# Two tiles of the TensorE array at a time for the small products of a hybrid recurrent decoder

## The diff under test

The products of the sample states (`XT` and those into `A_out`) go sample by sample with the two heads in turn, not head by head. The masked sample values `VMB` are laid out as 64 rows by 512 columns and no more as 32 by 1024: samples 0 to 3 on partitions 0 to 31, samples 4 to 7 on partitions 32 to 63, for which ScalarE copies the 32 rows of sample keys and values twice. Each half of the sample key-value product uses its own 32 rows. The two rank products `zw` and `za` use 64 rows each and no longer 128 with half the weights zero; they are issued in turn, after both banks are free.

```diff
-        ATT, KTK, SS, VMB, OSB, OSQ = ({n: carve(w) for n in "BC"} for w in (TOK, 5 * P, 4 * P, DEC_B * P, TOK, TOK))
+        ATT, KTK, SS, VMB, OSB, OSQ = ({n: carve(w) for n in "BC"} for w in (TOK, 5 * P, 4 * P, 4 * P, TOK, TOK))
...
-                        pool.tensor_tensor(blocks(VMB[n][0:DEC], P), bc(v[0:DEC, SEQ:SEQ + P], 1, DEC_B),
-                                           bc(K["maskd"][0:DEC], 2, P), ALU.mult).then_inc(S[f"{n}_vm"], 1)
+                        pool.tensor_tensor(blocks(VMB[n][0:2 * DEC], P), bc(v[0:2 * DEC, SEQ:SEQ + P], 1, DEC_B // 2),
+                                           bc(K["maskd"][0:2 * DEC], 2, P), ALU.mult).then_inc(S[f"{n}_vm"], 1)
...
+                    def pair_ranks():
+
+                        banks = [wait_free(pe, l, ph, turn, use) for use in ("zw", "za")]
+                        for a in range(2):
+                            for n, b in enumerate(banks):
+                                q = slice(HD * n, HD * n + HD)
+                                mm = pe.matmul(b[:, a, 0:HT], LWJ[q, n], TW[q, a * HT:(a + 1) * HT], start=True, stop=True)
+                                if a:
+                                    mm.then_inc(fullof(ph, ("zw", "za")[n]), 1)
...
-                    square(l, ph, turn, "zw", LWJ[:, 0], TW)
-                    square(l, ph, turn, "za", LWJ[:, 1], TW)
+                    pair_ranks()
...
-                    for h in range(2):
-                        q = slice(HD * h, HD * h + HD)
-                        for s in range(DEC_B):
+                    for s in range(DEC_B):
+                        for h in range(2):
+                            q = slice(HD * h, HD * h + HD)
                             mm = pe.matmul(b[q, 0, 4 * s:4 * s + 4], SD[q, HD * s:HD * s + HD], WQ[0][q, 8, 4 * s:4 * s + 4],
...
-                    for h in range(2):
-                        q = slice(HD * h, HD * h + HD)
-                        for s in range(DEC_B):
+                    for s in range(DEC_B):
+                        for h in range(2):
+                            q = slice(HD * h, HD * h + HD)
                             mm = pe.matmul(ob[q, 1, 4 * s:4 * s + 4], SD[q, HD * s:HD * s + HD], AR[q, 8, 1, 4 * s:4 * s + 4],
...
-                            mm = pe.matmul(b[:, a], KTK[n][0:DEC, SEQ:SEQ + P], VMB[n][0:DEC, a * 512:(a + 1) * 512],
+                            q = slice(DEC * a, DEC * a + DEC)
+                            mm = pe.matmul(b[:, a], KTK[n][q, SEQ:SEQ + P], VMB[n][q],
...
+                        act.activation(U_[DEC:2 * DEC, 3 * TOK + SEQ:3 * TOK + SEQ + P], b[0:DEC, 1, 0:P], ACT.Copy)
...
+                        act.activation(KTK[n][DEC:2 * DEC, SEQ:SEQ + P], b[0:DEC, 1, 0:P], ACT.Copy, **scale)
```

More of the change, by code:

```diff
@@ L2019 @@
     "eps": (3,), "lnhalf": (1,), "cos": (TOK,), "sin": (TOK,), "reset": (TOK,), "mnr": (2, 128), "ml": (2, HD),
-    "m16": (HD,), "m32": (HD,), "m64": (HD,), "maskb": (DEC_B,), "maskd": (DEC_B,), "hm": (8, C), "hmd": (3, DEC),
+    "m16": (HD,), "m32": (HD,), "m64": (HD,), "maskb": (DEC_B,), "maskd": (DEC_B // 2,), "hm": (8, C), "hmd": (3, DEC),
     "rc": (STAGES, RC_W),
@@ L2058, in constants @@
     k["maskb"] = two((s // DEC_T == np.arange(DEC_B)[None]) & (s < DEC))
-    k["maskd"] = (i[:, None] // DEC_T == np.arange(DEC_B)[None]).astype(f)
+    k["maskd"] = ((i[:, None] % DEC) // DEC_T == np.arange(DEC_B // 2)[None] + (DEC_B // 2) * (i[:, None] // DEC)).astype(f)
     hm = [i[:, None] == i[None]]
```

## The program it belongs to

```python
log_w = -jax.nn.softplus(-(w0 + jnp.tanh(wl) @ w2)) - 0.5   # rank 64
a = jax.nn.sigmoid(a0 + al @ a2)                            # rank 64
...
# RWKV-7, per token: the state meets kk and r
sa = jnp.einsum('bhvk,bhk->bhv', S, -kk_t)
...
return S, jnp.einsum('bhvk,bhk->bhv', S, r_t)
...
# retention, HGRN2: the new state, per sample
S = S * s_dec[:, None, None] + jnp.einsum('bhsd,bhsv->bhdv', kc * k_dec[..., None], vc)
```

## Where the time went without the edit

| | |
|---|---|
| time, median of 3 runs | 2701.03 us (2699.26 to 2701.26) |
| span of the profiled execution | 2696.1 us |
| TensorE busy, matmul | 2591.6 us (96%) |
| VectorE, ScalarE, GpSimd busy | 1327.6, 719.2, 1389.7 us |
| chain that ended last: TensorE, VectorE, ScalarE | 82%, 8%, 2% |

### Its profile

The page is one execution under the profiler, slowest core; times in us unless marked ns, Lnnn a source line. Parts: engine busy times, 40 slices in busy tenths (PEclk is TensorE's granted clock), DMA queues, the critical chain, the costliest instruction groups (busy, mean ns, idle before and its releaser), DMA issues.

```text
span 2696.1 us, 66331 instructions
## 1 busy us (share of the span) xinstructions
PE 2591.6 (96%) x25748; PEld 2468.8 (92%) x25748; DVE 1327.6 (49%) x1864; ACT 719.2 (27%) x1250; POOL 1389.7 (52%) x1187
## 2 busy tenths in 40 slices
PE   6999999999999999999999999999999999999996
PEld 6989899899899999999898998998998999999996
DVE  7535435345347633335664363453463566333455
ACT  4323323223233211112342232242232322111122
POOL 5435346255256555556762552543543566555564
PEclk9999999999999999999999999999999999999998
DMA  5112122022136422212421221221212353222132
GB/s 187 62 58 92 45 85 92 26 89 76 38 102 193 137 86 88 86 59 85 131 74 37 85 92 33 90 71 48 98 53 69 114 194 102 90 89 86 59 82 97
DMA packets 84687, 234.60 MB, mean 87 GB/s; under 512 B 12192, under 2 KB 16176, under 8 KB 83456
## 3 DMA queue, kind: packets, MB, share of 16 engines
q1 hardware_dynamic: 61632, 179.35, 20.8%
q10 hardware_dynamic: 19296, 39.66, 4.1%
q0 software_dynamic: 3552, 12.56, 1.4%
HBM read 199.55 MB, written 31.98 MB: 86 GB/s over the span
## 4 chain that ended last, share of the span: by engine, by line
PE 82%; DVE 8%; issue 3%; PEld 3%; ACT 2%; POOL 1%; DMA 0%; DVEq 0%; ACTq 0%; PEldq 0%; SPq 0%; POOLq 0%
PE psP L677 45%; PE psQ L677 15%; PE psQ L739 10%; PE psQ L1012 2%; PE psQ L732 2%; PEld psP L677 2%; PE psQ L985 1%; PE psP L1002 1%; PEld psQ L677 1%; PE psP L739 1%; PE psQ L977 1%; PE psP L996 1%; PE psQ L935 1%; DVE BIG L1770 1%; PE psP L959 0%
## 5 line engine op out<-in xcount | busy, mean ns | idle before, releaser
L520 POOL TENSOR_SCALAR WS<-W 128x512 fp32r<-128x512 f32 (+1 forms) x396 | 301.6, 762 | 722.8 <-PEq L671 405.5
L677 PE MATMUL psP<-HH,WS 128*128 128x272 f32 x2400 | 529.0, 306 | 11.8 <-DVE HL L1564 5.8
L677 PE MATMUL psP<-BIGR 128*128 128x272 f32 x3360 | 467.8, 289 | 7.8 <-PE psQ L677 3.7
L677 PE MATMUL psP<-HL,WS 128*128 128x272 f32 x2144 | 449.7, 292 | 0.0
L677 PE MATMUL psP<-HH,WR 128*128 128x272 f32 x2144 | 449.6, 292 | 0.0
L677 PEld LDWEIGHTS psP<-BIGR 128*128 128x128 f32 x3360 | 436.6, 188 | 13.0 <-issue 10.1
L522 POOL TENSOR_TENSOR WR<-W,WS 128x512 fp32r<-128x512 f32 x284 | 403.6, 1421 | 23.7
L677 PEld LDWEIGHTS psP<-HH,WS 128*128 128x128 f32 x2400 | 379.3, 192 | 30.9 <-issue 14.3
L677 PE MATMUL psQ<-BIGR,WS 128*128 128x272 f32 x2848 | 388.7, 288 | 1.5 <-DVE BIGR L1564 1.4
L677 PEld LDWEIGHTS psQ<-BIGR,WS 128*128 128x128 f32 x2848 | 367.9, 188 | 3.2 <-DVE BIGR L1564 2.9
L677 PEld LDWEIGHTS psP<-HL,WS 128*128 128x128 f32 x2144 | 343.8, 192 | 0.0
(11 more groups left out here) (297 smaller groups left out, 3393.6 us busy)
## 6 DMA issues: line engine op xcount, KB each, us to landing
W<-in_w_stage SPq DMA_DIRECT2D x88, 512.0 KB, 3.7
W<-in_w_f SPq DMA_DIRECT2D x88, 512.0 KB, 3.6
W<-in_w_gate SPq DMA_DIRECT2D x48, 512.0 KB, 3.9
W<-in_w_f SPq DMA_DIRECT2D x88, 256.0 KB, 2.6
gates_waiting<-GB ACTq DMA_DIRECT2D x48, 272.0 KB, 4.2
W<-in_w_br SPq DMA_DIRECT2D x48, 256.0 KB, 2.7
BIG<-gates_waiting ACTq DMA_DIRECT2D x36, 272.0 KB, 3.8
W<-in_w_out SPq DMA_DIRECT2D x16, 512.0 KB, 3.7
```

The costliest lines, as they stand in the source:

```text
L520: pool.tensor_scalar(high, src, 1.0, 0.0, ALU.mult, ALU.add).then_inc(high_part[q], 1)
L677: mm = pe.matmul(out[:, a, 0:HT], a_, x_[:, a * HT:(a + 1) * HT], start=(first and n == 0), stop=(last and n == 2))
```

## A guess before measuring

Inside the eight stages TensorE was taken as the bound, busy 96% of the span. Terms 13 + 14 + 7 + 3 - 2, less a few us, gave about 31 us: 2670 us, range 2655 to 2688.

## Measured

The kernel now needs 0.75% less time.

The kernel after the change took 2680.03 us (2678.05 to 2682.30), the kernel before 2700.15 us: a ratio of 0.9925, 95% interval 0.9911 to 0.9939. Timed once more together with a variant, in a later round, it took 2674.01 us against 2699.29 us, 0.9907 (0.9892 to 0.9922). The change makes the kernel 20 to 25 us faster.

The account below looks back on a forecast made before the run.

Parts of the forecast that it names:

- State products: Sample state products, twice a stage: alternating the heads brings 55 ns a record to 29 ns, saving 13 us over eight stages.
- row tiles sharing their columns overlap: Sample key-value and rank products: tiles that share their columns overlap, not seen in the trace before; chance three in four.
- Key-value products: Sample key-value products in two row tiles overlap in pairs: about 0.9 us less, twice a stage, 14 us.
- Rank products issued as a pair: The two 64-row rank products overlap: 0.9 us less than about 1.9 us, once a stage, 7 us.
- The granted clock: Fill behind the first state products: a shorter thin stretch may avoid the clock's fall, counted at 3 us.
- the way to a slower kernel: Row tiles don't overlap and the clock falls behind them: 41 us lost against 13 gained, 2729 us; slower 0.04.
- ScalarE's added copies: Four more 32-row copies a stage; one pair delays the third branch's keys near the stage's end, perhaps 2 us in all.
- new waits and for the doubt on row tiles: Whole kernel: a few us taken off the summed gains for new waits and for row tiles perhaps not overlapping.

## Afterwards

### Why the prediction was right, and where it was not

The forecast was 2670 us, 31 us less, from TensorE's shorter products. Measured were 20 us less at first and 25 us when the same kernel was timed again. The main cause is TensorE running the two heads' state products in turn: with that part alone in the kernel before, the time fell from 2699.29 to 2680.13 us, and in the traces these products are 11.5 us shorter. The row tiles of the key-value products add about 9 us; the pair of rank products adds nothing.

- State products, forecast 13 us by the pace of products that already alternate, 29 ns a record: 1.75 us became 1.03 us, 32 ns a record, twice in eight stages, 11.5 us. The step held; TensorE had nothing to wait for there.
- That row tiles sharing their columns overlap, given three in four: they do. The key-value products of the second branch went from 1.91 to 1.06 us. The Trainium skill, TensorEngine Tiling (Array Packing), Key Properties, says that different tiles can execute in parallel; this trace agrees, with 0.85 us saved.
- Key-value products, forecast 14 us: the second branch gave its 6.8 us, the third only 2.5 us. There the output products follow at once and need VectorE's states, which are ready at 230.68 us while TensorE is through 0.47 us earlier. The step that failed is counting both branches alike: what stood behind the second product was not read. With these products alone undone the kernel took 2684.52 us, 10.5 us more than the full change.
- Rank products issued as a pair, forecast 7 us: nothing. This step failed, twice over. The pair got 0.8 us shorter, but the third rank product uses the bank of the first, which ScalarE now empties 0.80 us too late; before, the second product covered that, and no wait stood there. And a wait further on sets the pace in six of eight stages: with a projection step put into the gap the 0.80 us wait vanished, yet the stretch from the pair to the first score product of the RWKV branch still took 29.58 us, against 29.56 us, because the next projection tile waits for VectorE to empty its bank at the end of a long chain. With the rank products alone undone the kernel took 2674.02 us, the same as the full change.
- The granted clock, counted at 3 us because a shorter stretch of thin products, those of few columns, may avoid the fall of the clock to its lower level behind the first state products: there it does. The stretch between the two state products took 5.54 us in all 48 stages of the six profiles with the heads in turn; with the heads apart, 8 of 16 stages took 7.06 to 7.11 us. That place gave 9.1 us in the profile, but in the first pair of profiles the rest of the kernel gave 8.9 us back, mostly at falls elsewhere, and the mean clock was 0.986 in both. In the repeated timing it was 0.987 to 0.989, against 0.984 to 0.988 for the kernel before, and about 4 us of its gain lie in the clock. At the same mean clock the two kernels are 21 to 24 us apart. So the term came to nothing in one timing and to about its size in the other; that falls avoided there would not come back elsewhere held only in part. One fall, put at some 1.7 us in the way to a slower kernel, costs 1.5 us in the traces. Over all executions on record the mean clock averages 0.9854 with the heads apart (32) and 0.9872 with the heads in turn (25).
- ScalarE's added copies, forecast to cost 2 us: not seen. In stages without a change of the clock the stretch from the second branch's output to the third branch's key-value products is unchanged to 0.03 us.

So the terms forecast came to 35 us, of which about 4 us were set aside for new waits and for the doubt on row tiles. What the waits took is three times that: all 7 us of the rank pair and some 5 us of the key-value products. The measured terms are 11.5, 9.3 and 0 us for the products and between nothing and about 4 us for the clock, 21 to 25 us; the two timings gave 20 and 25 us. The forecast was 6 to 11 us too large and stayed inside its range by the width of the range; that the repeated timing came nearer is luck of the clock. What stays open is why an execution has more or fewer falls. With the heads apart and the rest of the change in, six of eight stages had none behind the state products, so the order of the heads is not the only thing that places them. That the shorter stretch of thin products, and not something else in the new order, is what removes the falls there is argued, not shown.

### What to carry to other kernels

Thin products, records with few columns, can gain much from going to disjoint tiles of the array in turn: 55 ns a record became 32 ns with the order of two loops exchanged. Before counting a shorter group of products, look at the next one on the same engine: which bank does it need and who is emptying that bank, and what else does it wait for further on; here one overlapped pair was worth 0.85 us, one 0.31 us and one nothing. When two timings of one kernel differ by 6 us, compare the mean granted clocks before looking for a cause in the code: at the same clock the two kernels here differ by 21 to 24 us, while the medians gave 20 and 25 us. The thin products that are left, the sample outputs with 16 records of four columns (1.95 us), are where most of the remaining falls come; no run here shortened them.

### What the runs showed of the hardware

Two tiles of 32 rows, or of 64 rows, each with all 128 columns and a bank of its own, overlap nearly fully: four records of 512 columns in 1.06 us and no longer 1.91 us, and eight records of 272 columns in 1.12 us and no longer 1.89 us (with a projection step right behind them).

In these profiles the granted clock falls to its lower level, 1.2 GHz, for a short while behind thin products, although TensorE is busy 96% of the span: 76 of the 79 falls inside the stages begin within 1.8 us of the start of the last of a row of records with four columns. Groups of the fill then start every 0.45 us where they start every 0.25 us at 2.4 GHz, and one fall costs about 1.5 us. Falls do not come in every stage or every execution: the same kernel had mean clocks from 0.984 to 0.989 and medians of 2680.03 and 2674.01 us.
